# One decoder layer on eight cores: VectorE's dense reads behind the recurrence's sums, 64x64 matmuls grouped, a second value buffer, and the third pass's dense work spread over its rounds

## The chip, the cores and the metric

The kernel runs on all 8 cores of one Trainium2 chip, each with one prompt of 2048 tokens and 16 sample sequences of 8 tokens. Nothing is exchanged between cores. The time is that of the slowest core in microseconds (us). "PE" is TensorE, "DVE" VectorE, "ACT" ScalarE, "POOL" GpSimd, "SP" SyncE.

## What is computed

The reference, cut to what matters here (the rest is layout, norms and caches):

```python
xn = rmsnorm(x); proj = xn @ w_in                       # one wide input projection
y_conv = b_gate * conv3(c_gate * h) * silu(g_conv)      # "cv" work
# "recurrence": per head a 64x64 state S, one step per token
S = S*w - (S@kk) (kk*a)^T + v k^T ;  o = S @ r          # then group norm, bonus term, gate
y_mem = softmax(q K_mem^T / 16) V_mem * silu(g_mem)     # "mm" (prompt) and "sa" (sample caches)
merged = sum_i sigmoid(m_i) * (y_i @ w_branch_i)        # "mg" work
y = rmsnorm_final(x + merged @ w_out)                   # "out" work
```

Prompt and sample groups share the weights. Outputs are y of both groups, the memory keys and values, and all new states.

## The kernel before, in words

**Passes, rounds.** The prompt is cut into four passes of 512 tokens (p = 0 to 3). A pass has 16 prompt rounds: 8 pairs of heads (j) times 2 blocks of 256 tokens. The third pass (p = 2 = `PS`) has a sample round for each j besides, so 24 rounds; 72 rounds in all. A round runs the recurrence of its block in chunked form, on PE with 64x64 tiles:

- the head (`scan_head`): transposes, the products `s_SBK`, which DVE masks out of PSUM;
- six doubling stages k (`stage_at(k)`), each for two heads h: 8 small matmuls `ps<-s_XZY`, then ACT copies two of the products to `s_XZY`, and DVE adds the third to it (`z`, "the recurrence's sums");
- the transposed factor `s_WT` (8 matmuls, copied by ACT), and then the chain of four chunks c (`chain_at(c)`): PE makes U from the state `s_M`, DVE copies it (`s_U`), PE makes the new state from it, DVE adds it (`s_M`, `s_Mtmp`).

Beside it, `prep` makes the next round's r, k, v from two weight tiles ("rk": 16 matmuls of 256 columns at once; "vg": four groups of four, one at each of the stages 1 to 4), and `post` finishes the last round's output.

**Dense work.** All other matmuls are cut into places of two matmuls of 512 columns (or as much). `Plan` lays these jobs, in a fixed order written out in `body`, onto the places of `OPEN`: 30 in a prompt round, 35 in a sample round. A job takes four places mostly; its results go to PSUM bank 0 or 1 in turn, and a job waits until the reader of the job before last has read the bank. The readers stand at `PLAN.end(key)` plus a small number. In the third pass the jobs are used up in its 16th round; the last nine rounds carry next to none.

**Order.** Every piece of an engine's program yields a number, its planned time in units that are not microseconds, and `in_order` sorts each engine's instructions by it. A round is 20 units long (24 a sample round). Each engine then runs its list strictly in that order and waits on semaphores. So a number moved past another moves an instruction in front of another, and nothing else.

**Names the change touches.** On DVE: `conv` (taps a2, a3; u, sg, a4), `mem` (den: four reciprocals of 128 columns out of PSUM into `K.rd`; o0, o1), `merge` and the other readers of the dense banks. On PE: `prep` and `scan`. On POOL: `cache_v`, which loads the sample attention's values, 256x1024 for each of 16 sequences, into the one buffer `K.Vc` after the matmuls that read it (`("sa", b, "do")`).

## Time and profile before

| | |
|---|---|
| time, median of 3 runs | 2710.72 us (2710.38 to 2713.29) |
| the profiled execution | 2713.28 us; its span on the slowest core 2712.2 us |
| spans of the 8 cores | 2703.5 to 2712.2 us, granted clock 0.852 to 0.863 |
| PE busy | 2205.0 us (81%), 21611 matmuls |
| DVE, ACT, POOL busy | 1432.6 (53%), 1256.2 (46%), 823.9 us (30%) |
| chain that ended last | PE 57%, DVE 18%, ACT 12%, issue 7%, DMA 3%, POOL 2% |

All numbers are of core 7. A matmul's duration is its latency, and matmuls overlap: to see what one costs in a stream, take the distance from its start to the next one's. The granted clock of PE has two levels here, 1.0 (2.4 GHz) and 0.5 (1.2 GHz), and a stretch shows their mean. A round starts where PE transposes `s_AR`.

### The profile page before, as it was taken

What the parts mean: (1) busy time and instruction counts of PE and PEld (TensorE: products, weight loads), DVE (VectorE), ACT (ScalarE), POOL (GpSimd) and SP (SyncE); (2) the same over time, 40 slices, a digit from 0 to 9 for tenths busy, and PEclk for the clock granted to TensorE, in tenths of its full rate; (3) what the DMA queues carried; (4) which work ended last, traced back from release to release, by engine and by line L of the source; (5) the groups of instructions that cost most, each with busy time, mean ns of one, the idle gap of its engine ahead of it and who ended that gap; (6) DMA issues with size and microseconds to landing.
All of it is one profiled execution on the core that took longest, in us unless ns stands there. A gap on an engine that the chain in (4) does not pass through costs nothing.

```text
span 2712.2 us, 56064 instructions; the slowest of 8 cores (2703.5 to 2712.2 us)
## 1 busy us (share of the span) xinstructions
PE 2205.0 (81%) x21611; PEld 1194.2 (44%) x21611; DVE 1432.6 (53%) x3534; ACT 1256.2 (46%) x3109; POOL 823.9 (30%) x1534
## 2 busy tenths in 40 slices
PE   3787788777899988887889788767679999888898
PEld 2454444554444534333445333334444545533344
DVE  2555555434455565555556655565554545556542
ACT  2444444555555545444445443344444545544422
POOL 1322233332233222333343322322222333223232
PEclk8998898666899888998999878886658999878999
DMA  6357323772344363332545533331123333343476
GB/s 140 62 87 141 71 40 61 122 115 33 53 82 80 54 140 55 63 63 49 117 80 103 118 60 63 63 56 23 26 38 65 64 66 68 72 92 58 76 147 127
DMA packets 94829, 209.80 MB, mean 77 GB/s; under 512 B 40521, under 2 KB 42722, under 8 KB 94534
## 3 DMA queue, kind: packets, MB, share of 16 engines
q0 software_dynamic: 49744, 165.96, 37.3%
q1 hardware_dynamic: 44822, 40.26, 5.4%
q8 instruction: 175, 2.87, 0.4%
q14 instruction: 88, 0.72, 0.1%
HBM read 356.30 MB, written 15.82 MB: 137 GB/s over the span
## 4 chain that ended last, share of the span: by engine, by line
PE 57%; DVE 18%; ACT 12%; issue 7%; DMA 3%; POOL 2%; DVEq 0%; ACTq 0%; SPq 0%; POOLq 0%
PE ps L185 53%; PE ps L188 4%; ACT L191 3%; DVE s_dense L208 3%; DMA s_R<-cv 2%; ACT s_mb L191 2%; ACT s_XZY L194 2%; DVE s_dense L217 1%; ACT s_dense L191 1%; DVE s_XZY L205 1%; DVE s_M L201 1%; DVE s_xt L208 1%; DVE s_k L208 1%; ACT s_rn L191 1%; DVE s_s L211 1%
## 5 line engine op out<-in xcount | busy, mean ns | idle before, releaser
L185 PE MATMUL ps<-s_xnT,s_ring 128*128 128x512 bf16 (+1 forms) x4384 | 1009.4, 364 | 89.1 <-DVE s_k L208 56.3
L185 PEld LDWEIGHTS ps<-s_xnT,s_ring 128*128 128x128 bf16 x4384 | 388.7, 104 | 346.4 <-issue 111.5
L194 ACT CAST s_XZY<-ps 128x256 bf16<-128x256 f32 (+2 forms) x816 | 269.0, 334 | 372.0 <-PE ps L185 368.8
L224 POOL DMA_DIRECT2D s_ring<-wall x284 | 163.5, 577 | 749.3 <-PE ps L185 718.5
L205 DVE TENSOR_TENSOR s_XZY<-ps,s_XZY 128x128 bf16<-128x128 f32 (+1 forms) x672 | 189.1, 284 | 207.4 <-ACT s_XZY L194 195.6
L191 ACT ACT_TABLE_LOAD x153 | 196.3, 1283 | 196.3 <-PE ps L185 173.9
L185 PE MATMUL ps<-s_XZY 64*64 64x64 bf16 (+1 forms) x4704 | 228.2, 216 | 62.2 <-DVE s_XZY L205 52.3
L185 PEld LDWEIGHTS ps<-s_XZY 64*64 64x64 bf16 x4704 | 145.0, 113 | 249.6 <-DVE s_XZY L205 124.4
L191 ACT ACTIVATE s_dense<-ps 128x512 f32<-128x512 f32 (+1 forms) x208 | 120.7, 583 | 244.2 <-PE ps L185 242.3
L208 DVE SCALAR_TENSOR_TENSOR s_dense<-s_dense,ps 128x512 f32<-128x512 f32 (+2 forms) x176 | 116.7, 663 | 209.6 <-PE ps L185 117.0
L208 DVE SCALAR_TENSOR_TENSOR s_r<-ps,s_omu,s_mb 128x256 f32<-128x256 f32 x64 | 30.9, 484 | 197.6 <-ACT s_mb L191 167.5
L185 PE MATMUL ps<-s_U,s_tok 64*64 64x64 bf16 (+1 forms) x512 | 60.3, 232 | 76.4 <-DVE s_U L214 76.0
L191 ACT ACTIVATE s_Mst<-s_Mtmp,s_EB 128x64 f32<-128x64 f32 x128 | 44.8, 350 | 158.5 <-DVE s_Mtmp L205 158.4
L214 DVE CAST s_U<-ps 64x128 bf16<-64x128 f32 x272 | 75.8, 281 | 78.4 <-PE ps L185 74.7
L205 POOL TENSOR_TENSOR s_yR<-s_ot,s_gs 128x256 bf16<-128x256 f32 x64 | 46.8, 731 | 231.5 <-DVE s_ot L208 231.4
L191 ACT ACTIVATE s_mb<-ps,s_vecs 128x256 f32<-128x256 f32 x192 | 93.7, 488 | 28.7 <-PE ps L185 28.3
L185 PEld LDWEIGHTS ps<-s_U,s_tok 64*64 64x64 bf16 (+1 forms) x512 | 29.6, 113 | 172.0 <-DVE s_U L214 116.7
L185 PE MATMUL ps<-s_M,s_WT 128*64 128x128 bf16 x256 | 67.6, 264 | 44.5 <-DVE s_M L201 22.8
L205 POOL TENSOR_TENSOR s_w<-s_w,s_k 128x256 f32<-128x256 f32 (+1 forms) x72 | 50.0, 694 | 161.4 <-DVE s_k L208 161.3
L205 DVE TENSOR_TENSOR s_SBK<-ps,s_m 128x512 bf16<-128x512 f32 x128 | 82.4, 684 | 27.3 <-PE ps L185 27.1
L205 DVE TENSOR_TENSOR s_M<-ps,s_Mst 64x64 bf16<-64x64 f32 x256 | 56.4, 220 | 71.7 <-PE ps L185 68.3
L205 POOL TENSOR_TENSOR s_dense<-s_dense 128x512 f32<-128x512 f32 (+2 forms) x72 | 74.6, 1037 | 47.3 <-DVE s_dense L208 46.4
(245 smaller groups left out, 4286.1 us busy)
## 6 DMA issues: line engine op xcount, KB each, us to landing
s_ring<-wall POOLq DMA_DIRECT2D x284, 512.0 KB, 5.7
s_xt<-xall SPq DMA_DIRECT2D x34, 512.0 KB, 9.7
y<-s_xt SPq DMA_DIRECT2D x17, 512.0 KB, 2.7
s_R<-ck POOLq DMA_DIRECT2D x16, 512.0 KB, 6.4
s_R<-cv POOLq DMA_DIRECT2D x16, 512.0 KB, 6.4
s_R<-swkv SPq DMA_DIRECT2D x16, 256.0 KB, 4.9
wkvs<-s_R SPq DMA_DIRECT2D x16, 256.0 KB, 4.7
s_xt<-mem SPq DMA_DIRECT2D x2, 512.0 KB, 14.0
```

The costliest lines, as they stand in the source:

```text
L185: return self.put(self.e.matmul(out, lhsT, rhs, start=start, stop=stop))
L188: return self.put(self.e.transpose(out, in_, ident))
L191: return self.put(self.e.activation(out=out, in_=in_, func=func, **kw))
L194: return self.put(self.e.copy(out=out, in_=in_))
L201: return self.put(self.e.tensor_scalar(out=out, in0=in0, scalar1=s1, scalar2=None, op0=op0))
L205: return self.put(self.e.tensor_tensor(out=out, in0=in0, in1=in1, op=op))
L208: return self.put(self.e.scalar_tensor_tensor(out=out, in0=in0, scalar=s, in1=in1, op0=op0, op1=op1))
L211: return self.put(self.e.tensor_tensor_scan(out=out, data0=d0, data1=d1, initial=0.0, op0=ALU.mult, op1=ALU.add))
L214: return self.put(self.e.tensor_copy(out=out, in_=in_))
L217: return self.put(self.e.reciprocal(out=out, in_=in_))
L224: return self.e.dma_start(out=out, in_=in_)
```

## The change

The places of dense work, and three new functions that move instructions of DVE and POOL in the order:

```diff
-OPEN = sorted([1.25, 1.3, 3.15] + [stage_at(k) + 0.95 for k in range(6)] + [3.2, 11.0, 11.15, 11.3, 11.6]
-        + [chain_at(c) + z for c in range(4) for z in (0.25, 0.45, 0.95, 1.3)])
+OPEN = sorted([1.25, 1.3, 3.15, 3.2]
+              + [stage_at(k) + z for k, n in enumerate((2, 2, 1, 1, 0, 1)) for z in (0.95, 0.97)[:n]] + [11.0, 11.1, 11.2]
+              + [chain_at(c) + z for c in range(4) for z in (0.25, 0.45, 0.95, 1.3)])
+FREE = sorted([2.35, 3.5, 4.75] + [stage_at(k) + 1.37 for k in range(1, 6)] + [chain_at(c) + z for c in range(4) for z in (0.32, 0.96)])
+def behind(z):
+    s = round_of(z)
+    for lo, hi in [(stage_at(k) + 0.9, stage_at(k) + 1.36) for k in range(1, 6)] + [(chain_at(c) + 1.35, chain_at(c + 1) + 0.31) for c in range(3)]:
+        if lo <= z - s < hi:
+            return s + hi
+    return z
...
+SPARE = sorted([1.25, 1.3, 3.15, 3.2] + [stage_at(k) + 0.95 for k in (0, 0, 1, 2, 3, 5)] + [11.0, 11.1]
+               + [chain_at(c) + z for c in range(4) for z in (0.25, 0.95)])
...
-        for z in OPEN + ([19.6, 20.6, 21.4, 22.2, 23.0] if u.sample else []):
+        for z in SAMPLE if u.sample else SPARE if u.p == PS else OPEN:
```

A prompt round of the third pass has 20 places instead of 30, a sample round 23 instead of 35; the other passes keep 30. By the plan the third pass's jobs now end in its 23rd round (10 places there), the last round has none. `behind(z)` is put around the planned time of every DVE instruction that reads a dense bank, and of what follows it on POOL and SP. The order of four jobs in `conv_mem` changes with it (H and C of the next convolution in one, ahead of o0).

PE, `prep` and `scan`:

```diff
-                yield ((0.9, 1.0, 1.1, 1.2), (5.0, 6.2, 7.45, 8.7))[part][q]
+                yield ((0.9, 1.0, 1.1, 1.2), (6.8, 8.05, 9.3, 9.32))[part][q]
...
-        S0, S3, O = ps[3], ps[6], ps[7]
+        S0, MB, O = ps[3], (ps[6], ps[5]), ps[7]
+        yield 11.45
+        def early(c):
+            ...
+            for h in range(2):
+                mm(S0[...], K.XZY[HS(x), 2 * h + G, 64:128], K.LV[HS(x), 2 * h + G, :], h == 0, False)
+            ...
+            for h in range(2):
+                mm(MB[c % 2][HS(h), cc], K.tok[rows, G, 2, HS(h)], K.tok[rows, G, 3, HS(h)], True, False)
+            ...
+            for h in range(2):
+                mm(O[HS(h), cc], K.tok[HS(x), G, 3, HS(h)], K.SBK[HS(x), h, G, 192:256], True, False)
+        early(0)
         for c in range(4):
             yield chain_at(c)
-            for h in range(2):
-                mm(S0[...], K.XZY[...], K.LV[...], h == 0, False)
...
+            if c < 3:
+                early(c + 1)
```

On DVE the den job becomes one copy out of PSUM and four reciprocals within SBUF, each at its own place of `FREE`; the two taps of the convolution go to such places too. Several instructions of `prep` and `post` get later numbers, by 0.15 to 1.7 units:

```diff
-                ins = E.rcp(K.rd[:, 128 * q:128 * q + 128], o[:, 128 * q:128 * q + 128])
+            cp(K.rd[:, :], o[:, :]).then_inc(up((p, h, "sum")), 1)
+            read(key, "dve_mm", (p, h, "sum"))
+            for q in range(4):
+                yield den_at(p, h)[1 + q]
+                ins = E.rcp(K.rd[:, 128 * q:128 * q + 128], K.rd[:, 128 * q:128 * q + 128])
...
-            yield PLAN.end(key) + 0.75
+            yield taps_at(p, j)[0]
...
-        E.wait_ge(S["pe_sa"], (b - 1, "do"))
-        E.dma(K.Vc, K.cv[b].rearrange("(m p) c -> p m c", m=2)).then_inc(S["vb"].up(b, 16), 16)
+        E.wait_ge(S["pe_sa"], (b - 2, "do"))
+        E.dma(K.Vc[b % 2], K.cv[b].rearrange("(m p) c -> p m c", m=2)).then_inc(S[f"vb{b % 2}"].up(b, 16), 16)
```

**PE, from stage 4 to the first chunk of the chain.** Round (p = 1, j = 2, block 0), before: `s_XZY` rows are a stage's matmuls, 128x256 rows of `s_ring` the vg part, 128x512 rows dense places.

```order
L185 MATMUL ps<-s_xnT,s_ring 128x512 x2
L185 MATMUL ps<-s_XZY 64x64 x8
L185 MATMUL ps<-s_xnT,s_ring 128x256 x4
L185 MATMUL ps<-s_XZY 64x64 x8
L185 MATMUL ps<-s_yC,s_ring 128x512 x2
L185 MATMUL ps<-s_XZY 64x64 x8
L185 MATMUL ps<-s_yC,s_ring 128x512 x6
L185 MATMUL ps<-s_xnT,s_ring 128x512 x2
L185 MATMUL ps<-s_XZY,s_tok 64x64 x8
L185 MATMUL ps<-s_xnT,s_ring 128x512 x2
L185 MATMUL ps<-s_LV,s_XZY 64x64 x2
L185 MATMUL ps<-s_M,s_WT 64x128
```

The same stretch of the changed kernel:

```order
L185 MATMUL ps<-s_yC,s_ring 128x512 x2
L185 MATMUL ps<-s_XZY 64x64 x16
L185 MATMUL ps<-s_xnT,s_ring 128x256 x8
L185 MATMUL ps<-s_XZY 64x64 x8
L185 MATMUL ps<-s_yC,s_ring 128x512 x4
L185 MATMUL ps<-s_xnT,s_ring 128x512 x4
L185 MATMUL ps<-s_XZY,s_tok 64x64 x8
L185 MATMUL ps<-s_LV,s_XZY 64x64 x2
L185 MATMUL ps<-s_tok 64x64 x2
L185 MATMUL ps<-s_SBK,s_tok 64x64 x2
L185 MATMUL ps<-s_M,s_WT 64x128
```

The two heads' matmuls of a stage now stand together and the vg part behind both; between the `s_WT` matmuls (`s_XZY,s_tok`) and the first one that needs ACT's copy of them (`s_M,s_WT`) stood a dense place and two small matmuls, now stand six small ones. Counted over the whole program, PE changes its tile size (128x128, 64x64, 128x64, 64x128) 3949 times before and 2957 times now; in a full prompt round 63 times before, 44 now.

**DVE, head and first stage of the round** (p = 1, j = 6, block 0), before; `s_dense<-ps` and RECIPROCAL rows belong to dense jobs, `s_SBK` and `s_XZY` rows to the recurrence.

```order
L214 COPY s_ot<-ps 128x256
L208 SCALAR_TENSOR_TENSOR s_dense<-ps,s_dense 128x512
L217 RECIPROCAL s_dense<-ps 128x128
L205 TENSOR_TENSOR s_SBK<-ps,s_m 128x512
L217 RECIPROCAL s_dense<-ps 128x128 x3
L205 TENSOR_TENSOR s_SBK<-ps,s_m 128x512
L208 SCALAR_TENSOR_TENSOR s_r<-ps,s_omu,s_mb 128x256
L208 SCALAR_TENSOR_TENSOR s_k<-ps,s_omu,s_mb 128x256
L205 TENSOR_TENSOR s_XZY<-ps,s_XZY 128x2x64
```

The same round's start in the changed kernel:

```order
L214 COPY s_ot<-ps 128x256
L205 TENSOR_TENSOR s_SBK<-ps,s_m 128x512 x2
L217 RECIPROCAL s_dense<-s_dense 128x128 x2
L208 SCALAR_TENSOR_TENSOR s_r<-ps,s_omu,s_mb 128x256
L208 SCALAR_TENSOR_TENSOR s_k<-ps,s_omu,s_mb 128x256
L217 RECIPROCAL s_dense<-s_dense 128x128
L205 TENSOR_TENSOR s_XZY<-ps,s_XZY 128x2x64 x2
L205 TENSOR_TENSOR s_dense<-ps,s_dense 128x512
L217 RECIPROCAL s_dense<-s_dense 128x128
```

The reciprocals stand behind both `s_SBK` instructions, and a dense read behind a pair of the sums, no longer between.

## Rows read from the trace of the kernel before

**Rows 1.** The page's busy times: us (share of the span) and instructions.
```profile
PE 2205.0 (81%) x21611; PEld 1194.2 (44%) x21611; DVE 1432.6 (53%) x3534; ACT 1256.2 (46%) x3109; POOL 823.9 (30%) x1534
```
**Rows 2.** Busy time by stretch: length, engines' busy us (instructions), PE clock, DMA share, GB/s.
```profile
85.00:470.40 385.40, 312.08 (x3216) 175.72 (x3214) 212.13 (x528) 179.75 (x444) 119.41 (x237) 0.90 0.44 77
470.40:621.80 151.40, 115.42 (x1638) 82.53 (x1638) 63.60 (x194) 87.48 (x190) 50.37 (x99) 0.66 0.70 113
707.30:927.00 219.70, 203.07 (x1991) 103.29 (x1992) 117.67 (x313) 114.57 (x279) 74.18 (x137) 0.97 0.44 73
927.00:1237.20 310.20, 252.66 (x2308) 125.40 (x2308) 180.07 (x419) 148.16 (x364) 92.82 (x181) 0.89 0.42 76
2025.60:2350.20 324.60, 290.08 (x3117) 161.71 (x3118) 167.43 (x455) 165.34 (x419) 98.12 (x181) 0.93 0.37 69
2350.20:2539.10 188.90, 158.50 (x1414) 75.71 (x1415) 106.14 (x256) 88.58 (x223) 56.70 (x103) 0.88 0.44 79
```
**Rows 3.** The same view of three parts of the third pass.
```profile
1267.50:1457.90 190.40, 173.71 (x1667) 88.38 (x1667) 106.33 (x257) 91.03 (x235) 71.88 (x122) 0.97 0.54 98
1489.00:1788.80 299.80, 237.69 (x1944) 113.62 (x1945) 169.92 (x352) 118.22 (x307) 93.77 (x164) 0.83 0.42 74
1788.80:2025.60 236.80, 165.14 (x1936) 104.81 (x1934) 128.99 (x353) 114.45 (x316) 62.36 (x128) 0.63 0.18 30
```
**Rows 4.** PE's waits, 927 to 1237.2 us: us in total, times, longest.
```profile
PE ps L185 <- DVE s_U L214: 14.8, 11, 2.8
PE ps L185 <- DVE s_XZY L205: 12.4, 12, 2.8
PE ps L185 <- DVE s_SBK L205: 8.1, 6, 2.8
PE ps L185 <- DVE s_k L208: 8.0, 6, 3.4
```
**Rows 5.** PE's waits, 707.3 to 927 us.
```profile
PE ps L185 <- DVE s_SBK L205: 3.6, 4, 1.5
PE ps L185 <- DVE s_k L208: 3.5, 6, 0.8
PE ps L185 <- DVE s_XZY L205: 2.8, 5, 1.1
PE ps L185 <- DVE s_U L214: 1.0, 1, 1.0
```
**Rows 6.** Timeline of PE, a merge round at full clock: start us, us, what.
```profile
837.09 0.31 PE L185 MATMUL ps<-s_i64b,s_SBK 64*64 64x64 bf16 x8
837.23 0.29 PE L185 MATMUL ps<-s_tok,s_SBK 64*64 64x64 bf16 x8
837.46 1.04 PE L185 MATMUL ps<-s_yC,s_ring 128*128 128x512 bf16 x4
...
841.19 0.36 PE L185 MATMUL ps<-s_XZY 64*64 64x128 bf16 x8
841.49 0.61 PE L185 MATMUL ps<-s_yC,s_ring 128*128 128x512 bf16 x2
...
842.02 0.36 PE L185 MATMUL ps<-s_XZY 64*64 64x128 bf16 x8
```
**Rows 7.** Timeline of DVE, head of the round p = 1, j = 6, block 0.
```profile
1088.54 2.57 DVE L217 RECIPROCAL s_dense<-ps 128x128 f32<-128x128 f32 x3
1091.02 0.63 DVE L205 TENSOR_TENSOR s_SBK<-ps,s_m 128x512 bf16<-128x512 f32 x1
```
**Rows 8.** Timeline of the same merge round, from s_WT to the chain.
```profile
849.97 0.26 PE L185 MATMUL ps<-s_XZY,s_tok 64*64 64x64 bf16 x8
...
850.26 0.43 ACT L194 CAST s_WT<-ps 128x128 bf16<-128x128 f32 x2 [0.82 <-PE ps L185]
...
850.87 0.24 PE L185 MATMUL ps<-s_M,s_WT 128*64 128x128 bf16 x1
```
**Rows 9.** PE's waits, 470.4 to 621.8 us (the sample attention).
```profile
PE ps L185 <- DMA s_R<-cv: 17.3, 7, 4.5
```

More of the change, by code:

```diff
@@ L136 @@
         + [f"xt{q}" for q in range(NX)] + [f"oy{q}" for q in range(NX)] + [f"w{s}" for s in range(NS)]
-        + [f"okv{q}" for q in range(2)] + [f"kb{q}" for q in range(2)] + ["vb"])
+        + [f"okv{q}" for q in range(2)] + [f"kb{q}" for q in range(2)] + [f"vb{q}" for q in range(2)])
 class Sig:
@@ L537, with taps_at, den_at @@
 T_FIN = max(T_END, PLAN.end(("cv", NP - 1, 7, "B")) - 14.0)
+def taps_at(p, j):
+    if p == "S":
+        z = PLAN.end(("cv", p, j, "A"))
+        return z + 0.75, z + 0.95
+    z = next_free(behind(PLAN.end(("cv", p, j, "C")) + 0.15) + 0.5)
+    return z, next_free(z + 0.1)
+def den_at(p, h):
+    z = [behind(PLAN.end(("mm", p, h, "den")) + 0.15)]
+    for q in range(4):
+        z.append(next_free(z[-1] + 0.1))
+    return z
 def in_order(streams):
@@ L1503, in norm @@
         ts(K.xnb[q % 2][:], K.xt[q % NX][:], rs, ALU.mult).then_inc(S["dve_nrm"].up(("xn", key)), 1)
-        yield PLAN.end(key) + 0.15
+        yield behind(PLAN.end(key) + 0.15)
         E.wait_ge(S["pe_nrm"], key)
@@ L1521, in lora @@
         omu = K.omu[:, 24:25]
-        yield PLAN.end(key) + 0.2
+        yield behind(PLAN.end(key) + 0.2)
         E.wait_ge(S["act_lora"], ("m", p))
@@ L1533, in mem_nat @@
         q = key[1]
-        yield PLAN.end(key) + 0.2
+        yield behind(PLAN.end(key) + 0.2)
         E.wait_ge(S["pe_kv"], ("nat", q))
@@ L1550, in conv @@
             return
-        yield PLAN.end(key) + 0.15
+        z = behind(PLAN.end(key) + 0.15)
+        yield max(z, taps_at(p, j)[1] + 0.02) if x == "B" else z
         if p == "S":
@@ L1572, in conv @@
             if x == "G":
-                yield PLAN.end(key) + 0.2
+                yield behind(PLAN.end(key) + 0.2)
             E.wait_ge(S["act_cv"], ("g", c))
@@ L1624, in mem_sample @@
         h = key[1]
-        yield PLAN.end(key) + 0.2
+        yield behind(PLAN.end(key) + 0.2)
         E.wait_ge(S["act_mm"], ("S", h, "g"))
@@ L1635, in attend @@
         o = bank(key)
-        yield PLAN.end(key) + 0.15
+        yield behind(PLAN.end(key) + 0.15)
         E.wait_ge(S["pe_sa"], (b, x))
@@ L1651, in merge @@
             return
-        yield PLAN.end(key) + 0.15
+        yield behind(PLAN.end(key) + 0.15)
         m = K.mgi[p, ct, i]
@@ L1667, in merge_sample @@
             return
-        yield PLAN.end(key) + 0.15
+        yield behind(PLAN.end(key) + 0.15)
         m = K.mgi["S", ct, 0]
@@ L2015, in conv @@
         if x in "BA":
-            yield z + (0.7 if x == "B" else 1.0)
+            yield max(behind(z + 0.15) + 0.55, taps_at(p, j)[1] + 0.5)
             E.wait_ge(S["dve_cv"], ("a4", c))
@@ L2029, in mem @@
             return
-        yield PLAN.end(key) + 0.6
+        yield max(behind(PLAN.end(key) + 0.15), den_at(p, h)[4]) + 0.45
         dv = int(x[1])
@@ L2041, in attend @@
             return
-        yield PLAN.end(key) + 0.5
+        yield behind(PLAN.end(key) + 0.15) + 0.35
         E.wait_ge(S["dve_sa"], (b, "o"))
@@ L2069, in merge @@
             return
-        yield PLAN.end(key) + 0.6
+        yield behind(PLAN.end(key) + 0.15) + 0.45
         E.wait_ge(S["dve_mg"], (p, ct, i))
@@ L2083, in merge_sample @@
             return
-        yield PLAN.end(key) + 0.6
+        yield behind(PLAN.end(key) + 0.15) + 0.45
         E.wait_ge(S["dve_mg"], ("S", ct, 0))
@@ L2230, in kv_store @@
     def kv_store(q):
-        yield PLAN.end(("nat", q)) + 0.6
+        yield behind(PLAN.end(("nat", q)) + 0.2) + 0.4
         E.wait_ge(S["dve_kv"], q)
```

121 lines of the change are left out of this document (66 added, 55 removed).

## The prediction

> **What bounds the kernel now.** I read four views in this order.
>
> The page first: PE is busy 81% of the span, DVE 53%, nobody else over 46% [rows 1]. So PE is the nearest thing to a bound, but 507 us of it are idle, and its busy time depends on its clock.
>
> Then busy time by stretch [rows 2, 3], cut where the plan changes the kind of dense work. Per round:
>
> - "merge" rounds (branch and output matmuls, 30 places): 219.7 us for 7, 31.4 each, PE busy 92%, clock 0.97. The ten of the last pass (324.6 us) take 32.5.
> - "conv" rounds (convolution and memory branch, 30 places too): 310.2 for 8, 38.8 each, PE busy 81%, clock 0.89. The first ten of pass 0 take 38.5, the five whole ones of the last pass 37.8.
> - third pass: six merge rounds 31.7 each, seven conv rounds 42.8, then nine rounds without dense work at 26.3, where PE is busy 165.14 of 236.8 us at clock 0.63.
>
> The places are equal in number, so the 7 us between merge and conv rounds are no work of PE's: they are idle time (7.2 us a round against 2.4) and the lower clock.
>
> Then who ended PE's waits in both kinds [rows 4, 5]. In conv rounds DVE's copy of U, the sums (`s_XZY`), the masked head products (`s_SBK`) and `s_k`: 43.3 us over 8 rounds, 5.4 each; in merge rounds the same four make 10.9 over 7, 1.6 each. DVE is only 58% busy there (180.07 of 310.2), so the waits come from the order in its queue. The timeline shows one: three reciprocals of a den job, 2.57 us, run before the second `s_SBK` at 1091.02 [rows 7], and `s_SBK` ends PE waits of up to 2.8 us [rows 4].
>
> Last, the timeline of a merge round at full clock [rows 6], for the price of a change of tile size. A group of 64x64 matmuls starts at 841.19, two matmuls of 512 columns at 841.49, the next group at 842.02. The two take 0.53 us; in a stream 512 columns at 2.4 GHz are 0.213 each, 0.43 for both: 0.10 for going into 64x64. Going out: eight small ones followed by eight of the same size take 0.14 (837.09 to 837.23), eight followed by a 128x128 one 0.23: 0.09. I take 0.10 for each change.
>
> The Trainium skill ("TensorEngine Tiling (Array Packing)", Key Properties) says that changing the tiling mode drains the engine; "TensorE: Matmul & The Clock Gate" (Single matmul latency) puts a drain at about 175 ns. By that figure the 19 changes saved in a round would be 3.3 us and not 1.9. The timeline has 0.09 to 0.10, and that decides.
>
> **The change part by part**, against the profiled execution's 2713.3 us (span 2712.2 and 1.1 around it; the median of the runs is 2.6 lower). Rounds outside the third pass: 17 merge, 23 conv that stand wholly beside a recurrence, 4 of sample attention.
>
> A. Grouping. 19 changes fewer in a full round, 1.9 us. Against it a new wait: from the first `s_WT` matmul to the first one that needs ACT's copy it is 0.90 us now (849.97 to 850.87), and 0.43 of it was a dense place [rows 8]. ACT begins at 850.26 and one copy is some 0.22, so with six small matmuls in place of the dense one PE will idle about 0.35 us. Net 1.55 a round. Merge rounds are PE's own, so all of it: 17 x 1.55 = 26. In conv and attention rounds PE waits anyway; half: 27 x 1.55 / 2 = 21. Together 47; bounds 10 (all turned into waits) and 68.
>
> B. `s_k`. The vg part waited for k between the heads of stage 1; now it stands behind stage 2, a stage (0.83 us, 841.19 to 842.02 [rows 6]) or two later. The wait is 1.0 us in a conv round, 0.5 in a merge round [rows 4, 5]. Merge 17 x 0.5 = 8.5, conv half of 23: 11.5. Together 20; bounds 5 and 31. Late next are the sums.
>
> C. DVE's order. The other three waits are 35.3 / 8 = 4.4 us a conv round and 7.4 / 7 = 1.1 in a merge round. Were dense reads no hindrance, conv rounds would be as merge rounds: 23 x 3.3 = 76. The convolution's taps and the reciprocals still have to run, in gaps of about a stage, and there is one copy more for each den (a TENSOR_TENSOR of 128x512 out of PSUM, `s_SBK`, is 0.63 [rows 7]; 16 of them, 10 us of DVE that has 42% free). I take half, 38; bounds 0 and 76.
>
> D. Clock. Half of the way from 0.89 to 0.97 is 0.93, and 252.66 / 8 = 31.6 us of PE's work in a conv round shrinks by 1.3: 30 over 23 rounds. It hangs on C and part turns to waits: 20; bounds 0 and 55.
>
> E. Third pass, 24 rounds, with the same jobs over 23 of them. If a round were PE time alone plus stalls: a merge round loses 10 places (12 in sample rounds) of 0.43 us, 31.7 - 4.5 = 27.2, just above the bare 26.3, so I take 27.5; ten of them, 275. A conv round has 11.1 us over a merge round; two thirds of it stay with two thirds of the work, 7.4, so 27.3 + 7.4 = 34.7; twelve, 416. Two rounds nearly bare, 53. Sum 744, against 788.4 now (190.4 + 299.8 + 236.8 and the two rounds between, 61.4): 44 less. A to D act on the conv ones too, some 1.3 us each as they wait more: 16. Together 60; bounds -60 (below) and 115 (all 24 near the bare 26.3 with half of the conv excess).
>
> F. Second value buffer. PE waits 17.3 us for the values [rows 9]. The load of the sequence after next now starts a whole sequence earlier (6 of a round's 30 places, 151.4 / 4 / 5 = 7.6 us). DMA is 70% busy there [rows 2], so not all of it: 13; bounds 0 and 17.
>
> Sum: 47 + 20 + 38 + 20 + 60 + 13 = 198. 2713.3 - 198 = 2515; less the 2.6 by which the median is lower, 2513 us. The tail behind the last round has no recurrence beside it and stays.
>
> **The rivals.**
>
> 1. *DVE's order gives nothing* (C and D at 0, B and the conv part of A at their low ends): the reads that move behind the sums merely make the next job wait for its bank. For it: DVE's work is the same and four or five dense reads stand in a round. Against: DVE is 42% idle. 2713 - 26 - 5 - 44 - 13 - 3, about 2622.
>
> 2. *Nearly all stalls go*: conv rounds come to 33 us, A to D at their high ends, E 80, F 17: 68 + 31 + 60 + 45 + 80 + 17 = 301, 2410. For it: merge rounds with the same places run at 31.4. Against: DVE would be 67% busy in them.
>
> 3. *The thinner rounds of the third pass lose the clock.* With 20 places PE would be busy some 23 us (203.07 / 7 = 29.0 less 4.5 and 1.5) of 28. Rounds busy 81% keep 0.89, busy 70% (165.14 of 236.8) drop to 0.63 [rows 2, 3]. At 0.63 the 23 us become 36, the 23 rounds near 38, the pass 870 us: 82 more in place of 60 less. 2513 + 142 = 2655. By the Trainium skill ("TensorE: Matmul & The Clock Gate", HAM oscillation) idle gaps between bursts of matmuls make the engine fall back to half clock. That is this rival; the traces bear it only where no dense work stands.
>
> 4. *Slower: the banks are held.* Two PSUM banks serve all dense jobs, and the job after next starts only when DVE has read. If a read moved behind the sums costs PE a wait of 0.7 us, four in each of 68 dense rounds make 190 us. What is left without B, C and D (26 + 21 + 44 + 13 = 104, 125 with all of A) does not pay for it: 2713 + 65 = 2778. It decides from 0.46 us a read. Against it: a job has four places, over a microsecond and a half, between its end and the next use of its bank, and a read is put off by at most 0.46 units of the plan.
>
> 5. *No effect in sum*: small gains eaten by the `s_WT` wait and colder rounds, about 2710.
>
> **How the numbers follow.** Forecast 0.62, rival 1 0.13, rival 2 0.09, rival 3 0.06, rival 4 0.06, rival 5 0.04. The predicted time is the forecast's, 2513. The range takes in rivals 1 and part of 2, 2425 to 2640. 0.2% (5.4 us) is about what a measurement of this kernel can tell from no change. Faster by more: 0.62 + 0.13 + 0.09 + 0.06 and a third of rival 5, 0.91; within: 0.02; slower: rival 4 and the rest, 0.07.
>
> **What the profile will show.** A: merge rounds of pass 1 at about 29.5 us, PE idle before `s_M,s_WT` from ACT's `s_WT` in nearly every round. B: no `s_k` among PE's waits. C, D: conv rounds of pass 1 near 34 us at clock 0.93, `s_SBK` gone from the waits. E: third pass near 728 us, no stretch at clock 0.63. F: `s_R<-cv` under 5 us. I am wrong if conv rounds stay at 38, if the sparse rounds take over 35 us at a lower clock, or if PE's waits show `s_dense` as a new first line.

## The result, and the profile after

| | before | after |
|---|---|---|
| median (range of the runs) | 2711.55 us (2710.38 to 2713.29) | 2422.86 us (2418.51 to 2426.17) |
| ratio, 95% interval | | 0.8934 (0.8915 to 0.8953) |
| span of the slowest core | 2712.2 us | 2424.8 us |

The change takes 289 us, 10.7%. The forecast was 198 us (2513 us), and the result lies 2 us below the range's lower end of 2425 us; rival 2, to which 0.09 was given, named 2410 us. Direction right, size too small by 90 us.

Below, a difference in us is the difference of two ratios times 2712 us. The ratios leave out disturbed runs, so that they, and not the medians, are compared (one kernel's median lies 90 us above its ratio for that reason).

The slowest core of after is core 4, of which 247 matmul records are missing. The busy times of core 7, whose records are complete, over its whole span:

```profile
0.00:2413.70 2413.70, 2022.97 (x21611) 1126.03 (x21611) 1443.95 (x3550) 1236.77 (x3109) 825.65 (x1534) 0.90 0.48 87
```

Against [rows 1]: DVE does the same work (1432.6 before). PE is busy 182 us less on a core with all its records, and idle 116 us less (507.2 before, 390.7 now). So most of the gain is not idle time.

After by stretch, core 4, with the columns of [rows 2]: first ten rounds; sample attention; three rounds without dense work; merge and conv rounds of pass 1; the third pass in two parts; merge and conv rounds of the last pass.

```profile
83.10:437.80 354.70, 289.44 (x3184) 171.50 (x3215) 213.72 (x532) 176.73 (x442) 118.54 (x238) 0.89 0.45 84
437.80:559.30 121.50, 100.72 (x1642) 76.33 (x1640) 64.46 (x194) 85.78 (x189) 49.88 (x99) 0.75 0.91 147
559.30:629.50 70.20, 54.20 (x695) 34.34 (x694) 42.52 (x127) 42.15 (x109) 19.56 (x45) 0.72 0.19 31
629.50:829.20 199.70, 185.13 (x1973) 100.02 (x1998) 118.74 (x314) 112.25 (x279) 74.62 (x138) 0.97 0.47 80
829.20:1103.00 273.80, 222.58 (x2276) 116.19 (x2304) 183.38 (x423) 145.50 (x365) 94.42 (x181) 0.93 0.48 88
1103.00:1399.80 296.80, 250.18 (x2799) 137.96 (x2838) 183.77 (x468) 157.06 (x419) 106.51 (x198) 0.91 0.44 78
1399.80:1803.40 403.60, 314.39 (x3248) 173.18 (x3293) 258.52 (x597) 194.62 (x522) 139.87 (x252) 0.83 0.38 70
1803.40:2086.50 283.10, 259.64 (x3076) 154.85 (x3116) 168.97 (x454) 160.35 (x414) 96.78 (x179) 0.95 0.40 79
2086.50:2255.00 168.50, 142.12 (x1395) 71.57 (x1414) 109.52 (x257) 87.32 (x226) 59.65 (x105) 0.89 0.50 90
```

The same stretches of before: three rounds without dense work, and the third pass in the same two parts of 11 and 13 rounds; the others are in [rows 2].

```profile
621.80:707.30 85.50, 60.14 (x689) 36.44 (x689) 42.42 (x127) 42.99 (x109) 20.01 (x45) 0.64 0.19 32
1237.20:1617.20 380.00, 323.88 (x3112) 169.09 (x3113) 218.40 (x512) 180.74 (x470) 124.83 (x225) 0.90 0.49 92
1617.20:2025.60 408.40, 301.28 (x3021) 168.55 (x3021) 225.33 (x549) 176.81 (x472) 120.36 (x224) 0.72 0.25 41
```

Per round, forecast beside it:

| stretch | before | after | gain | forecast |
|---|---|---|---|---|
| 17 merge rounds | 32.0 | 28.4 | 3.6 | 2.05 |
| 23 conv rounds | 38.5 | 34.7 | 3.8 | 3.8 |
| 4 of sample attention | 37.9 | 30.4 | 7.5 | 4 |
| 3 without dense work | 28.5 | 23.4 | 5.1 | 0 |
| 24 of the third pass | 32.9 | 29.2 | 3.7 | 2.5 |

The number for conv rounds came as forecast (not its reasons, as shown below). All the others gained more. The gain of the three rounds without dense work is the most telling, since nothing in the forecast's sum could act there but the `s_k` wait and a few tile-size changes.

PE's waits over the whole program, before and then after (us in total, times, longest):

```profile
PE ps L185 <- DVE s_U L214: 76.0, 69, 3.8
PE ps L185 <- DVE s_XZY L205: 69.5, 92, 2.8
PE ps L185 <- DVE s_k L208: 57.5, 59, 3.7
...
PE ps L185 <- DVE s_SBK L205: 37.3, 34, 2.8
...
PE ps L185 <- DVE s_M L201: 22.8, 28, 1.7
```

```profile
PE ps L185 <- DVE s_M L201: 49.3, 40, 2.8
PE ps L185 <- DVE s_XZY L205: 44.0, 76, 3.5
PE ps L185 <- DVE s_SBK L205: 41.7, 46, 2.5
...
PE ps L185 <- DVE s_U L214: 34.4, 46, 3.4
PE ps L185 <- ACT s_WT L194: 25.6, 66, 1.6
...
PE ps L185 <- DVE s_k L208: 0.8, 1, 0.8
```

`s_k` is gone, `s_U` and `s_XZY` are much lower, `s_SBK` is not, and the waits of PE's matmuls for `s_M` have doubled (22.8 to 49.3 us; those of its transposes, L188, fell from 25.6 to 10.3). One cause shows on DVE, in a round that has no dense read to move. First before, then after (start us, us, what; the round's last sums and its chain of four steps):

```profile
666.43 0.48 DVE L208 SCALAR_TENSOR_TENSOR s_v<-ps,s_omu,s_mb 128x256 f32<-128x256 f32 x1
666.83 0.28 DVE L205 TENSOR_TENSOR s_XZY<-ps,s_XZY 128x128 bf16<-128x128 f32 x1
667.02 0.41 DVE L208 SCALAR_TENSOR_TENSOR s_gs<-s_gs,ps 128x256 f32<-128x256 f32 x1
667.35 0.28 DVE L205 TENSOR_TENSOR s_XZY<-ps,s_XZY 128x128 bf16<-128x128 f32 x1
668.71 0.28 DVE L214 CAST s_U<-ps 64x128 bf16<-64x128 f32 x1 [1.08 <-PE ps L185]
...
670.35 0.42 DVE L208 SCALAR_TENSOR_TENSOR s_v<-ps,s_v 128x256 f32<-128x256 f32 x1
671.34 0.48 DVE L208 SCALAR_TENSOR_TENSOR s_rn<-s_k,s_vecs,s_rn 128x256 f32<-128x256 f32 x1 [0.57 <-ACT s_rn L191]
671.86 0.29 DVE L214 CAST s_U<-ps 64x128 bf16<-64x128 f32 x1
...
674.25 0.27 DVE L214 CAST s_U<-ps 64x128 bf16<-64x128 f32 x1
...
676.19 0.29 DVE L214 CAST s_U<-ps 64x128 bf16<-64x128 f32 x1 [0.26 <-PE ps L185]
```

```profile
575.41 0.49 DVE L205 TENSOR_TENSOR s_XZY<-ps,s_XZY 128x128 bf16<-128x128 f32 x2 [0.79 <-PE ps L185]
576.01 0.48 DVE L208 SCALAR_TENSOR_TENSOR s_v<-ps,s_omu,s_mb 128x256 f32<-128x256 f32 x1
576.41 0.41 DVE L208 SCALAR_TENSOR_TENSOR s_gs<-s_gs,ps 128x256 f32<-128x256 f32 x1
576.84 0.28 DVE L214 CAST s_U<-ps 64x128 bf16<-64x128 f32 x1
...
578.39 0.29 DVE L214 CAST s_U<-ps 64x128 bf16<-64x128 f32 x1 [0.41 <-PE ps L185]
578.72 0.42 DVE L208 SCALAR_TENSOR_TENSOR s_v<-ps,s_v 128x256 f32<-128x256 f32 x1
579.06 0.48 DVE L208 SCALAR_TENSOR_TENSOR s_rn<-s_k,s_vecs,s_rn 128x256 f32<-128x256 f32 x1
...
580.62 0.28 DVE L214 CAST s_U<-ps 64x128 bf16<-64x128 f32 x1
...
582.73 0.29 DVE L214 CAST s_U<-ps 64x128 bf16<-64x128 f32 x1
```

Before, v and the gate stood between the last sums, and two operations of the preparation ahead of the second copy of U: v times gate (`s_v<-ps,s_v`) and `kkn`, the normalised key (`s_rn<-s_k,s_vecs,s_rn`), which waited 0.57 us for ScalarE with the chain behind it. The four copies of U are 7.5 us apart from first to last before, 5.9 after. These operations moved because 17 planned times of the preparation and the closing were changed too, by 0.05 to 1.23 units. The description of the change names them in one sentence (its 0.15 to 1.7 units are not right), and the forecast's sum has no term for them.

### The profile page after: what moved, and what is told of

The parts are those of the page before. It is cut to its first block, busy times and chain, and to the rows that moved or that the text cites. A ratio compares the mean times of both kernels' runs of the same rounds, so it can differ in the third digit from the quotient of the medians.

```text
span 2424.8 us, 55780 instructions; the slowest of 8 cores (2409.7 to 2424.8 us)
## 1 busy us (share of the span) xinstructions
PE 2000.3 (82%) x21364; PEld 1130.5 (47%) x21611; DVE 1444.6 (60%) x3550; ACT 1235.0 (51%) x3109; POOL 826.6 (34%) x1534
## 4 chain that ended last, share of the span: by engine, by line
PE 59%; DVE 17%; ACT 13%; issue 8%; POOL 2%; DMA 2%; DVEq 0%; another core or an unknown queue 0%; ACTq 0%; SPq 0%; POOLq 0%
PE ps L185 55%; PE ps L188 4%; ACT L191 3%; DVE s_dense L208 2%; ACT s_dense L191 2%; DVE s_M L201 2%; ACT s_XZY L194 1%; DVE s_xt L208 1%; DVE s_SBK L205 1%; DVE s_R L205 1%; ACT s_xnb L191 1%; DVE s_XZY L205 1%; ACT s_rn L191 1%; DVE s_dense L205 1%; ACT s_m L191 1%
## 5 line engine op out<-in xcount | busy, mean ns | idle before, releaser
L185 PE MATMUL ps<-s_xnT,s_ring 128*128 128x256 bf16 (+1 forms) x4204 | 926.0, 354 | 58.6 <-DVE s_dense L208 16.1
L185 PEld LDWEIGHTS ps<-s_xnT,s_ring 128*128 128x128 bf16 x4384 | 396.5, 103 | 273.5 <-issue 71.2
L194 ACT CAST s_XZY<-ps 128x256 bf16<-128x256 f32 (+2 forms) x816 | 257.0, 336 | 252.4 <-PE ps L185 249.0
L205 DVE TENSOR_TENSOR s_XZY<-ps,s_XZY 128x128 bf16<-128x128 f32 (+1 forms) x672 | 175.0, 284 | 126.1 <-ACT s_XZY L194 97.6
L185 PE MATMUL ps<-s_XZY 64*64 64x64 bf16 (+1 forms) x4704 | 181.0, 208 | 50.3 <-DVE s_XZY L205 39.5
L185 PEld LDWEIGHTS ps<-s_XZY 64*64 64x64 bf16 x4704 | 128.0, 110 | 180.2 <-DVE s_XZY L205 135.2
L202 POOL TENSOR_SCALAR s_w<-s_w 128x256 f32<-128x256 f32 (+1 forms) x72 | 30.3, 421 | 312.0 <-ACT s_w L191 311.9
L185 PE MATMUL ps<-s_M,s_WT 128*64 128x128 bf16 x256 | 66.4, 259 | 83.4 <-DVE s_M L201 49.3
L191 ACT ACTIVATE s_mb<-ps,s_vecs 128x256 f32<-128x256 f32 x192 | 93.4, 487 | 59.5 <-PE ps L185 59.3
L185 PEld LDWEIGHTS ps<-s_M,s_WT 128*64 128x64 bf16 x256 | 28.4, 111 | 161.0 <-DVE s_M L201 70.8
L185 PEld LDWEIGHTS ps<-s_U,s_tok 64*64 64x64 bf16 (+1 forms) x512 | 28.9, 110 | 135.4 <-DVE s_U L214 80.6
L185 PE MATMUL ps<-s_U,s_tok 64*64 64x64 bf16 (+1 forms) x512 | 58.6, 226 | 34.6 <-DVE s_U L214 34.4
```

What stands on the lines that cost most here:

```text
L185: return self.put(self.e.matmul(out, lhsT, rhs, start=start, stop=stop))
L191: return self.put(self.e.activation(out=out, in_=in_, func=func, **kw))
L194: return self.put(self.e.copy(out=out, in_=in_))
L202: return self.put(self.e.tensor_scalar(out=out, in0=in0, scalar1=s1, scalar2=s2, op0=op0, op1=op1))
L205: return self.put(self.e.tensor_tensor(out=out, in0=in0, in1=in1, op=op))
```

## The experiments

Six parts make up the change: **times** (those 17), **group** (places in pairs, vg products behind stage 2), **behind** (dense reads, reciprocals and taps behind the sums), **chain** (its matmuls grouped, a second bank), **buffer**, **spread** (the third pass's places). Each was taken out of after; four were put into before alone. The new order of four jobs in `conv_mem` is a seventh part that was never run by itself: it stays in every kernel made from after by taking a part out, and it is also in b_group, b_behind and the two kernels that join parts. b_behind has four of its dense places closer together besides, as a_ungroup has. So the worths of "group" and "behind" alone hold the jobs' order, and those within after do not.

### Four parts, first look

b_spread, added to before; a_nobehind, a_ungroup and a_oldchain, taken out of after:

```diff
 b_spread
-        for z in OPEN + ([19.6, 20.6, 21.4, 22.2, 23.0] if u.sample else []):
+        for z in SAMPLE if u.sample else SPARE if u.p == PS else OPEN:
 a_nobehind (reciprocals and taps at their old places too; the jobs' new order stays)
 def behind(z):
-    (...)
+    return z
 a_ungroup
-              + [stage_at(k) + z for k, n in enumerate((2, 2, 1, 1, 0, 1)) for z in (0.95, 0.97)[:n]] + [11.0, 11.1, 11.2]
+              + [stage_at(k) + 0.95 for k in range(6)] + [11.0, 11.1, 11.2, 11.3]
-                yield ((0.9, 1.0, 1.1, 1.2), (6.8, 8.05, 9.3, 9.32))[part][q]
+                yield ((0.9, 1.0, 1.1, 1.2), (5.0, 6.2, 7.45, 8.7))[part][q]
 a_oldchain (scan() as in before)
-        S0, MB, O = ps[3], (ps[6], ps[5]), ps[7]
+        S0, S3, O = ps[3], ps[6], ps[7]
```

> The kernel before with the third pass's places alone changed (20 in a prompt round, 23 in a sample round). Theory 1, the one of the prediction: the recurrence sets a floor of 26 us a round, the third pass comes to about 745 us instead of 788, 2666 in all; the rest of what the changed kernel gained there needs the other parts. Theory 2: spreading alone gives all of the third pass's gain (788 to 700 us), 2623 in all, since the clock stays up. Theory 3: the thin rounds lose the clock, no gain or a loss, 2700 or more.

> The changed kernel with DVE's dense reads, taps and reciprocals (out of PSUM again) at their old planned times. Theory 1: the reads between the sums cost conv rounds 3.3 us each and those of the third pass as much, 2423 + 75 = 2498, with s_SBK among PE's waits again. Theory 2: with the small matmuls grouped DVE's order hardly matters, under 2445.

> The changed kernel with one dense place at each of the six stages and four behind them, and the vg part between the heads of the stages 1 to 4 as before: 3437 changes of tile size instead of 2957. Theory 1: a change costs 0.10 us and the wait for k comes back, 2423 + 48 + 45 = 2516. Theory 2: only the changes of tile size count, 2471, and k is no wait since DVE is free earlier.

> The changed kernel with the chain's matmuls in the old order and in one bank: 3489 changes of tile size. Theory 1: changes of size cost 53 us, the new wait for s_WT gives 15 back, and the matmuls that now stand ahead of the chain shorten the recurrence itself: 2423 + 53 - 15 + 30 = 2491, with the rounds 14 to 16, which have no dense work, longer than 23.4 us on average by some 3. Theory 2: no part of the recurrence is shortened, 2461 and rounds 14 to 16 unchanged.

Measured: b_spread 1.0107 (1.0089 to 1.0126), 29 us slower than before: the loss of its theory 3. a_nobehind 0.9395 (0.938 to 0.9411), so "behind" is worth 125 us, 50 more than theory 1 had; PE's waits for `s_SBK` are 59.4 us in it. a_ungroup 0.9321 (0.9301 to 0.9342), 105 us, 12 more than theory 1; the waits for `s_k` are back at 57.8 us. a_oldchain 0.9073 (0.906 to 0.9087), 38 us, theory 2. In none of the last three did rounds 14 to 16 go back to 85 us: 70.7, 73.2 and 70.3. What shortened them was still missing.

### The other three, and the times in before

```diff
 a_nospread
-        for z in SAMPLE if u.sample else SPARE if u.p == PS else OPEN:
+        for z in OPEN + ([19.6, 20.6, 21.4, 22.2, 23.0] if u.sample else []):
 a_onebuf (cache_v() as in before)
-        K.Vc = [z.bitcast(BF16).rearrange("p (m c) -> p m c", m=2) for z in (R[:, 2048:3072], dt[:, 3074:4098])]
+        K.Vc = R[:, 2048:3072].bitcast(BF16).rearrange("p (m c) -> p m c", m=2)
 a_oldprep (b_prep: the same lines the other way round, in before)
-    -1.85  8.55  11.02 11.04 13.93 13.92 14.55 15.72 15.74   VectorE, preparation
+    -2.2   7.6   9.9   10.5  12.7  13.55 14.2  14.7  15.6
-    6.05 7.3 16.35 17.52   VectorE, closing;   9.4 9.75   ScalarE;   11.4 17.9   GpSimd
+    5.8  6.4 16.2  16.8                        9.15 9.7              10.3 17.2
```

> The kernel after with one part taken back: dense places of the third pass as in the kernel before (30 places a round until the dense work is done, then rounds without any). Everything else stays. Theory 1 (what the result suggests): spreading pays only together with the other parts: with them 20 places fit beside a recurrence that otherwise waits, and rounds 43 to 55, which would be bare, run at a high clock. Then taking it back costs the 44 us that the prediction gave it or somewhat more: third pass 745 us or over, in all 2465 to 2480 us. Theory 2: as alone (before with spreading alone was 29 us slower), spreading loses: then this kernel is faster than after, about 2395 us, and the third pass's gain of 88 us came from the other parts. Theory 3: bare rounds have become so short (23.4 us in rounds 14 to 16 of after, 28.5 before) that the two ways are equal within 10 us: the third pass near 700 us either way.

> The kernel after with one value buffer, loaded as in the kernel before. Theory 1 (the prediction's term F): PE waits again for the values, 13 to 17 us in all, attention rounds 10 to 13 from 121.6 to some 135 us, in all about 2436 us. Theory 2: the attention rounds shortened by 30 us mostly through the buffer, since a late load holds up everything queued behind it in five sequences: then 2445 to 2455 us. Theory 3: since the rounds are shorter now, each load has less time to come, so the wait is more than before: over 25 us, 2450 or more.

> The kernel after with the 17 planned times of the preparation and the closing of a round (VectorE's k, v, gate, kkn, A, T, B, the variance and the centring; two of ScalarE, two of GpSimd) put back to those of before. Theory 1: these times are what shortened the rounds without dense work (14 to 16: 28.5 us each before, 23.4 after, and none of the three other parts taken back changed that): then rounds 14 to 16 go back to about 28 us each and the whole costs 60 us or more, since every round of 72 has it: 2480 to 2500 us. Theory 2: they only follow the grouping, and the rounds without dense work are short because the s_k wait of PE is gone: then rounds 14 to 16 stay at 23.4 and the whole within 15 us of after.

> The kernel before with these 17 planned times as in after, and nothing else. Theory 1 (the times shorten the recurrence by themselves): rounds 14 to 16 go from 28.5 to about 24 us each, in all 2640 us or less. Theory 2 (they only follow the grouping of the vg part behind the second stage): within 15 us of before, or slower, since v and the gate come later while the vg products still stand between the heads.

Measured: a_nospread 0.8912 (0.8896 to 0.8929): the interval overlaps that of after, so spreading is worth nothing, and theory 3 stands: 695.9 us for the third pass against 700.4. a_onebuf 0.9007 (0.899 to 0.9024), 20 us, all in rounds 10 to 13 (140.9 us against 121.6): more than theory 1 had, at the low edge of theory 2 (median 2446.07 us), and PE's wait for the values is 22.3 us, under the 25 of theory 3. a_oldprep 0.9598 (0.9574 to 0.9623): the times are worth 180 us, three times what its theory 1 had as the least; rounds 14 to 16 are back at 86.9 us. b_prep 0.9707 (0.9685 to 0.9728): alone they take 79 us off before, theory 1, with rounds 14 to 16 at 76.1 us. PE's first waits of a_oldprep:

```profile
PE ps L185 <- DVE s_XZY L205: 100.2, 156, 3.0
PE ps L185 <- DVE s_U L214: 88.7, 83, 4.0
```

Both are more than twice those of after (44.0 and 34.4), with every dense read still behind the sums. By what it costs to take out, this is the largest part of the change.

### Which times, and two more parts alone

a_prepchain has nine of the old times (12.7, 13.55, 14.2, 14.7, 15.6, 16.2, 16.8, 17.2, -2.2), a_prepstage the other eight. b_behind and b_group are before with one part of after and the jobs' order; one line of each stands here for many:

```diff
 b_behind
-        yield PLAN.end(key) + 0.15
+        yield behind(PLAN.end(key) + 0.15)
 b_group
-            self.use(("vg", u.p, u.j), z + 4.9, z + 8.8)
+            self.use(("vg", u.p, u.j), z + 6.7, z + 9.4)
```

> The kernel after with only those planned times put back that lie in the chain of the four steps and behind it (v times gate 12.7, kkn 13.55, A 14.2, T 14.7, B 15.6, the closing products 16.2, 16.8 and 17.2, the first of the next round -2.2). Putting back all 17 cost 183 us. Theory 1 (these stand on VectorE ahead of the copy of U, and two of them wait for ScalarE there, so every chain step waits with them): 110 to 180 us of the 183, 2530 to 2600 us, with the waits for U on TensorE at 80 us or more, as with all 17 put back. Theory 2 (the times in the stages matter more, since the sums wait behind v and the gate): under 70 us, below 2490.

> The kernel after with only those planned times put back that lie in the six stages (rkk 7.6, v 9.9, gate 10.5, the variance 5.8, the centring 6.4; ScalarE's v copy 9.15 and 9.7; GpSimd's 10.3). Theory 1 (the chain's times carry the 183 us): 10 to 60 us, below 2480. Theory 2 (the stages' times carry it: in after the vg products end behind the last stage, so v and the gate at 9.9 and 10.5 wait for them with the last two sums behind them): over 100 us, 2525 or more, with the waits for the sums (s_XZY) on TensorE near 98 us.

> The kernel before with VectorE's dense reads behind the recurrence's sums and the changed order of the convolution's jobs, and nothing else. Within after this part was worth 128 us. Theory 1 (the parts are independent): 2590 us or less. Theory 2 (one wait must go at a time: the dense reads were not the last thing that a sum or a copy of U waited for as long as the preparation's operations stand there): under 60 us, 2660 to 2720. The prediction's own terms for it were 38 + 20 = 58.

> The kernel before with the 64x64 stages grouped (places in pairs behind a stage) and the vg products moved behind stage 2, and nothing else. Within after this part was worth 109 us. Theory 1 (independent: fewer tile-size changes and no wait for k, each saved wherever it stands): 2600 to 2620 us, the s_k waits of 57 us gone. Theory 2 (v and the gate, still planned early on VectorE, now stand and wait for the later products, with the sums behind them): under 40 us or slower, 2680 or more, with s_XZY waits above 90 us.

Measured: a_prepchain 0.9238 (0.9196 to 0.9281), 82 us; a_prepstage 0.9219 (0.9175 to 0.9263), 77 us. Each half lies between its two theories: they weigh the same. Each brings back its own wait of PE; first a_prepchain, then a_prepstage:

```profile
PE ps L185 <- DVE s_U L214: 91.9, 86, 3.8
PE ps L185 <- DVE s_XZY L205: 44.1, 76, 3.1
```

```profile
PE ps L185 <- DVE s_XZY L205: 103.5, 155, 4.1
...
PE ps L185 <- DVE s_U L214: 34.9, 44, 3.6
```

The times in the chain make the waits for U, those in the stages the waits for the sums, and neither touches the other.

b_behind 0.9719 (0.9672 to 0.9766), 76 us faster than before: between its two theories. b_group 1.0061 (1.0034 to 1.0089), 17 us slower than before, theory 2. Its waits of PE:

```profile
PE ps L185 <- DVE s_XZY L205: 148.3, 178, 3.6
PE ps L185 <- DVE s_U L214: 70.7, 72, 3.8
```

The 57.5 us for `s_k` are gone from its list, but the sums went from 69.5 to 148.3 us. Theory 2 put that down to v and the gate waiting on DVE for the later products. DVE's own waits do not bear this out: its v operation waits 24.5 us in 8 times, against 18.9 in 15 before, and its gate never. The wait that grew is ACT's: its `s_mb` operations, v's among them, wait for PE's products. First before, then b_group:

```profile
ACT s_mb L191 <- PE ps L185: 28.3, 53, 4.5
```

```profile
ACT s_mb L191 <- PE ps L185: 93.5, 64, 3.5
```

In a conv round of b_group v's `s_mb` starts at 950.30 us after waiting 0.83, ACT's copy of a stage's products stands behind it at 950.67, and DVE's sum, at 950.96, has waited 1.17 for that copy; v runs on DVE before the next sum, at 951.65. So in that round the late products hold up a sum through ACT's queue, and on DVE v and the gate stand between the sums. In after ACT's wait is still 59.3 us, with the sums at 44.0. Which of DVE's and ACT's times matters was not separated: a_prepstage puts back eight at once, two of them ACT's. Nor was the jobs' order, which b_group has too.

### Do the parts need each other?

b_prepgroup is before with times and group (and the jobs' order); b_prepgroupbehind has "behind" as well.

> The kernel before with two parts together: the grouping of the 64x64 stages with the vg products behind stage 2, and the 17 planned times; nothing else. Alone the grouping made before 17 us slower and the times 78 us faster. Theory 1 (they need each other: the later v and gate products only pay once VectorE asks for them late): clearly more than the 61 us of the sum, 140 to 180 us, 2535 to 2575 us, s_k waits gone and s_XZY waits below 70 us. Theory 2 (the parts add up as they stand alone): 2645 to 2665 us. Theory 3 (the times need the dense reads out of the way, not the grouping): 80 to 110 us, 2605 to 2640.

> The kernel before with grouping, the 17 planned times and VectorE's dense reads behind the sums; against after it lacks the chain's new order, the second value buffer and the third pass's places. Within after these three are worth 40, 24 and 0 us. Theory 1 (with the three large parts in, the rest adds up): 2423 + 64 = 2487, 2475 to 2500 us. Theory 2 (the chain's order matters less or more without the others): outside of that by over 15 us.

Measured: b_prepgroup 0.9542 (0.9523 to 0.9561), 124 us where the parts alone sum to 62: they need each other, though by less than theory 1 had and more than theory 3 (the sums still end 87.5 us of PE's waits). b_prepgroupbehind 0.9096 (0.908 to 0.9111), 245 us, 7 us under the range of its theory 1; "behind" adds 121 on top of the two, and chain, buffer and spread the last 44, close to the 52 that they are worth one by one. The gain does not split into terms: four parts alone sum to 109 us (79 + 76 - 17 - 29), the six taken out one by one to 462 (180 + 125 + 105 + 38 + 20 - 6), and together they are 289. The jobs' order stands twice in the first sum and not in the second; what it is worth is not known, but b_prepgroup and b_prepgroupbehind both have it, and there "behind" is worth 121 us, close to the 125 within after.

### Is the order around the copy of U understood?

In after, v times gate (0.42 us) and `kkn` stand between the copy of U and M's update of step 2, and `s_M` ends 49.3 us of PE's waits. The first was moved ahead of the copy of U, then behind M of step 2 (`kkn`, issued after it, goes along), then behind the sums of step 3:

```diff
 a_vearly
-        yield 13.93
+        yield 13.85
 a_best (with a_vearly and the places of a_nospread)
     s = round_of(z)
+    if STARTS[56] <= s < STARTS[66]:
+        return z
 a_vlate_p3 (with the two edits of a_best but not of a_vearly)
-        yield 13.93
+        yield 14.52
 a_vend_p3 (the same, v times gate issued after B, the last product of the preparation)
-        yield 13.93
+        yield 16.4
```

> The kernel after with one planned time changed: VectorE's product of v and the gate (s_v<-ps,s_v, 0.42 us) at 13.85 in place of 13.93, so that it stands ahead of the copy of U of step 2, not behind it with kkn. It waits for nothing there (in before it started as soon as M's sums of step 1 were done), and in a round without dense work VectorE was idle 0.41 us before that copy. Theory 1: M of step 2 then comes 0.35 us earlier in rounds where VectorE is idle there: 5 to 25 us in all, 2398 to 2418. Theory 2: the idle time ahead of the copy is gone in dense rounds, and the copy of U, on which the chain waits, comes later by as much as M comes earlier: within 5 us of after, or slower.

> The kernel after with three edits: the third pass's places as in before (worth 0 to 4 us by the run on that), VectorE's product of v and the gate ahead of the copy of U of step 2, and the dense reads of rounds 56 to 65 not moved behind the sums (without any moved reads these ten rounds took 277.1 us, with them 283.2). Theory 1: the three add up: 10 to 30 us faster than after, 2393 to 2413. Theory 2: the ten rounds were short only because reciprocals and taps stood at their old places too, and the v product pays nothing: within 5 us of the kernel without the spreading, 2414 to 2423.

> The kernel after with three edits: the third pass's places as in before; rounds 56 to 65 without the move of dense reads; and VectorE's product of v and the gate planned at 16.4, behind the sums of step 3, where nothing waits behind it for long, while kkn stays behind the copy of U of step 2. The base for it is 2418.5 us (after with the third pass's places of before), and the ten rounds gained 5.7 us in the run before. Theory 1: M of step 2 comes 0.35 to 0.42 us earlier in the rounds where TensorE waited for s_M (49.3 us in all in after): 10 to 25 us, 2390 to 2405 us, the s_M waits at 35 us or less. Theory 2: the product costs step 4 what it gives step 2: 2410 to 2420 us.

> As the kernel a_vend_p3, but with the product of v and the gate planned at 14.52, behind M of step 2 together with kkn. Theory 1: M of step 2 comes 0.8 us earlier (two operations less ahead of it) and kkn's wait for ScalarE no longer holds it: 15 to 35 us under the base of 2418.5, 2385 to 2403 us. Theory 2: the copy of U of step 3 now comes behind three operations in a row (v, kkn, A), 1.3 us, and the gain of step 2 is lost there: 2410 us or more, with the waits for U (34.4 us in after) above 50.

Measured: a_vearly 0.899 (0.8976 to 0.9003), 15 us slower than after: theory 1 fell, and so did the premise that the operation waits for nothing. Two views of a_vearly show it, DVE's waits and then PE's:

```profile
DVE s_v L208 <- ACT s_rn L191: 37.7, 31, 2.2
```

```profile
PE ps L185 <- DVE s_U L214: 56.9, 68, 3.7
```

After has 9.5 us in 16 times in the first line, and before 42.6 in 33:

```profile
DVE s_v L208 <- ACT s_rn L191: 42.6, 33, 4.5
```

```profile
DVE s_v L208 <- ACT s_rn L191: 9.5, 16, 1.3
```

So a planned time changed by 0.08 brings back most of this wait of DVE, with the copy of U behind it. a_best 0.8971 (0.8957 to 0.8984) is 10 us slower than after, outside both theories, since it has the same operation ahead of U; its rounds 56 to 65 take 281.7 us against a_vearly's 287.4.

a_vend_p3 0.9421 (0.9408 to 0.9433), 132 us slower than after. PE waits for the moved operation itself, since its next products go into the bank that it reads, which neither theory had:

```profile
PE ps L185 <- DVE s_v L208: 121.3, 63, 3.9
```

a_vlate_p3 is at 0.8867 (0.8856 to 0.8878), median 2409.46 us (2405.79 to 2441.97): 18 us faster than after, and the intervals are apart, so this version beats both kernels. It lies between its two theories. Three edits stand in it together; from a_best it differs only in the place of v times gate (13.85 there, 14.52 here), and this is worth 28 us. Its `s_U` and `s_M` lines:

```profile
PE ps L185 <- DVE s_U L214: 41.8, 57, 3.4
...
PE ps L185 <- DVE s_M L201: 20.4, 25, 2.3
```

Against after, `s_M` lost 28.9 us and `s_U` gained 7.4. By stretch the gain stands in rounds 56 to 65, 269.4 us against 283.2 in after and 281.7 in a_best; the other stretches are within 4.4 us of after, but for the stretch behind the last round, 5 us longer. Why it shows there alone was not tried.

## Where the 289 us came from

PE's time was split with the trace's records of matmuls and granted clock: idle; loss by clock (half of what PE was busy while the granted clock was 0.5, that is 1.2 GHz; a_ungroup has 66 us of busy time at a granted 0.81 besides, which count 12 us); the rest, which is its work at 2.4 GHz. For each kernel the fastest core that has all its matmul records:

| kernel | idle | loss by clock | work | changes of tile size |
|---|---|---|---|---|
| before | 499 | 311 | 1894 | 3949 |
| b_prep | 438 | 275 | 1900 | 3949 |
| b_behind | 474 | 256 | 1892 | |
| b_group | 546 | 316 | 1855 | |
| b_spread | 514 | 314 | 1903 | 4055 |
| after | 386 | 205 | 1819 | 2957 |
| a_oldprep | 504 | 275 | 1813 | 2957 |
| a_nobehind | 458 | 278 | 1805 | 2957 |
| a_ungroup | 418 | 258 | 1851 | 3437 |
| a_oldchain | 365 | 233 | 1856 | 3489 |

The change gives back 113 us of idle time, 106 of clock and 75 of work. Undoing the times or "behind" costs 70 and 73 us of clock beside 118 and 72 of idle time, and no work. Undoing the grouping costs 53 us of clock, 32 of idle time and 32 of work. The chain's order is work (37 us) and clock (28), with 21 us more idle time in exchange. Kernels with the same number of changes differ by up to 14 us in this column (1805 to 1819), so a difference of that size means nothing.

## Why the prediction was wrong, step by step

- **A, grouping**, 47 (10 to 68). 992 fewer changes gave 75 us of work, 0.076 each; the 532 of the chain 37 us and the 480 of a_ungroup 32 us, 0.07 each; 0.10 was taken. The new wait was sized well: PE waits for ACT's `s_WT` 7 times in the seven merge rounds of pass 1, 2.0 us, 0.29 each (0.35 taken). Merge rounds of pass 1 take 28.5 us (29.5 named). The term's mechanism held, but it counted no clock, and without the times the grouping loses 17 us: it was no term that stands by itself (the jobs' order is in that run too).
- **B, `s_k`**, 20 (5 to 31). The wait is gone (57.5 to 0.8 us). "Late next are the sums" was right, and should have been carried on: in b_group the sums take all of it.
- **C, DVE's order**, 38 (0 to 76). The mechanism is there, worth 76 us alone and 125 within after, C and D together having 58. `s_SBK` was to leave the waits and did not (37.3 us before, 41.7 after). "Behind" does lower it, from 59.4 to 41.7 us within after, but the dense reads were moved behind the sums and not behind the masked head products, and spreading raises it: without it (a_nospread) it is 30.8 us.
- **D, clock**, 20 (0 to 55). This term was mis-sized most of all those priced: 106 us. Conv rounds of pass 1 are at 0.93 and 34.2 us as forecast. But the clock rose from 0.66 to 0.75 in the attention [rows 2], where the prediction did not look for a low clock though its own rows show one, and from 0.72 to 0.83 in the second part of the third pass; D looked at conv rounds alone.
- **The conv rounds' 3.8 us** came out by luck. Taking the times out of after lengthens the 23 conv rounds by 41 us, 1.8 each, and the forecast had nothing for them there; taking out "behind" costs 2.9 each, where C and D had 2.5. The parts overlap, and their true sum happens to be the forecast's.
- **E, third pass**, 60 (-60 to 115). It is 88 shorter, near the upper end, but not by what E said. The 44 us for spreading are 0 (a_nospread), and 29 us slower without the other parts (b_spread: third pass 820.5 us, clock 0.80 against 0.81). The step that failed is the floor: "just above the bare 26.3", as if a bare round were fixed. It was bound in good part by the order of DVE's and ACT's instructions (28.5 us in rounds 14 to 16 before, 25.4 with the times alone, 23.4 after): in a_nospread the nine rounds without dense work take 23.9 us each, and the 13 rounds from 43 on 359.6 us; in after, where they carry dense work, 403.6, and the 11 before them 296.8 against 336.3: what the one part gains the other gives back.
- **F, second buffer**, 13 (0 to 17). 20 us by a_onebuf. PE's wait for the values was 17.3 us [rows 9], is gone now, and is 22.3 in a_onebuf, probably because the shorter rounds leave each load less time (not tested by itself). A wait of the slow kernel is no upper bound.
- **The step that failed most is one that is missing**: the 17 planned times, which the sum put at nothing without a reason. It went through the change part by part and left out the largest one, 79 us alone and 180 within after. The bare rounds were in the profile, with PE idle 8.5 us in each and clock 0.64, and no dense read there to blame.

Rival 1 (DVE's order gives nothing) and rival 4 (banks held) did not come: PE's waits for `s_dense` stay second-rank, 17.2 us on their first line against 19.3 before. Rival 2 (nearly all stalls go) had its total, 301 us, near the result, with the wrong split; it also says "at their high ends" but takes 60 and 45 for C and D, whose bounds are 76 and 55. Rival 3 (thin rounds lose the clock) did not come. Spreading alone does lengthen the third pass, by 32 us, but over the whole program PE's loss by clock is 314 us against 311, while its idle time is 514 against 499 and its work 1903 against 1894; and in after the thin rounds 43 to 55 run at 0.83. The lower bound of 2425 us came from taking in rival 2 only in part.
